# Six weight chunks kept in the ring from the halo into head pair 0's job, and x loads issued between a window's units, in a hybrid decoder layer on eight cores

## The chip, the cores and the metric

The kernel runs on 8 cores of one Trainium2 chip. Every core runs the same program on its own slice: half of one of four prompt sequences (4096 tokens) and 16 of 128 sample tokens. Each core has TensorE (PE), VectorE (DVE), ScalarE (ACT), GpSimd (POOL) and SyncE (SP); 16 DMA engines move data. The metric is the device time of the slowest core in microseconds.

## The reference, cut to what matters

```python
h = rms_norm(x)                                   # D = 1024
parts = split(einsum("ntd,de->nte", h, w_in))     # 8448 columns = 66 chunks of 128
# mixer A: groups g = 1, 2, 3 with (window, dilation) (128,1), (512,4), (2048,16), 8 heads of 64
q, k = rms_norm per head;  v as it is
o_g, lse_g = dilated_prompt(q, k, v, window, dil) # query t reads t - j*dil, j = 0 .. window/dil
o_a = sum_g softmax_g(lse) * o_g
# mixer B: 8 query heads, 2 kv heads, window 128, with sinks
mixed = sigmoid(g_a) * ((o_a * silu(z_a)) @ w_branch_a) + sigmoid(g_b) * ((o_b * silu(z_b)) @ w_branch_b)
y = x + mixed @ w_out
# besides: a decode step for the sample tokens, and updated key/value buffers (copies of the caches)
```

A query in a core's first 2048 tokens reads keys and values of up to 2048 tokens before the core's slice. The core computes these itself from `xh`, the 2048 tokens ahead: the **halo**.

## The kernel before, in words

The normalised, transposed activations of 2048 tokens (a **superblock**; a core has two, `NSB` = 2) lie in `xT`, in four windows of 512 tokens; those of the halo in `xTh`. Work on TensorE is cut into **units** (`MU`), in the list `M`. `norm_unit` is a projection of 512 tokens with one weight chunk (8 matmuls of 128x512), a square on ScalarE (`sq`), a block-ones matmul (`bonesB`) for the head sums, `Ln` and `Exp` on ScalarE (`nl`), and a multiply on VectorE. `v_unit` computes values with tokens on partitions (32 matmuls of 128x128), `silu_unit` the gate z. Units without matmuls carry loads and small steps.

Order of `M`:

1. head and halo: `p0_parts` loads a block of 128 tokens (`ld`, on SP's queue, into one of four buffers `XST`, shown as `rb`), squares and scales it (`p1`, ScalarE and VectorE), transposes it (`p2`, TensorE, `ps<-identB,rb`). Units for K and V of groups 3, 2, 1 of head pairs c = 0 to 3 and for mixer B follow; results are stored to `scr_kh`, `scr_vh`, `scr_kb`, `scr_vb` by POOL's queue. Blocks of the first superblock are woven in.
2. a job for each head pair c, keyed `("a", c)`, with both superblocks. For a superblock: K3 and Q3 of windows 0 to 2; K1, K2, V1, V2 of window 0; K3 and Q3 of window 3; V3; then Q1, Q2, ZA of window 0, and all seven of K1, K2, V1, V2, Q1, Q2, ZA for each of windows 1 to 3. In job 0 a window's part of `xT` is replaced after its last use by the second superblock's: four loads, then `p1` and `p2` as `side` units, at most three before each unit of the next window. Other jobs reload `xT` from `scr_x`.
3. mixer B's job, then the gates, the merge and the output.

Attention tiles (list `A`: scores, `Exp` to `expt`, mask multiply to `pt`, values) are run between units at a rate. Stores of the result of a window, `scr_ab<-ra`, go by SP's queue, and each waits for its tiles and for POOL's two multiplies.

The **ring** `WB` holds 12 weight chunks (shown as `rw`). A program goes through the chunks in order of first use: each takes the slot whose chunk has the earliest last use, and is loaded 16 units before its first use, or 2 units after the slot's last use if that is later. The key of a chunk is (phase, chunk), so that the halo's ("h", V1 of pair 0) and the job's (("a", 0), V1 of pair 0) are two loads of the same weights. The loads cast float32 to bf16 and are issued on POOL's queue, in program order with POOL's own work and its stores.

The second half of a `norm_unit` is deferred (`dfr`). The main loop runs it after the sixth matmul of the next unit, or, if the next unit has no matmuls, before that unit's `post`:

```python
        for n, p in enumerate(u.pe):
            p()
            if n == 5:
                for f in dfr:
                    f()
                dfr = []
        if u.post is not None:
            if not u.pe and dfr:
                for f in dfr:
                    f()
                dfr = []
            u.post()
```

`copyw` sets how much of the bulk copy of the caches (`sa<-ca`, HBM to HBM, on ACT's queue) a unit pays for: 0 for units keyed "h", 1 for keyed jobs.

Of the kernel before, what the change touches and what calls it, by code (L numbers as in the profile page):

```python
# [199 lines left out]
SBT = 2048  # L200
# [5 lines left out]
def CH_K(g, c): return 12 * (g - 1) + 4 + c  # L206
def CH_V(g, c): return 12 * (g - 1) + 8 + c
# [18 lines left out]
def build_program(NSB, NS, with_sample=True, with_copy=True):  # L226
# [118 lines left out]
    K3R, b_K3R = RC.many("k3r", 2, [128, SBT], BF16)  # L345
# [159 lines left out]
    def v_unit(ck, toks, tok_fn, rb, outs, nslot, flag=False, vout=None):  # L505

        bank = [None]
        n = len(toks)

        def mm(i, k):  # L510
            w, bw = Wt[ck]
            off, step = toks[i]
            S.op(PE, lambda e: e.matmul(PS[bank[0]][:, 128 * i:128 * i + 128], lhsT=tok_fn(k, off, step), rhs=w[:, k, :],
                                        start=(k == 0), stop=(k == 7)), reads=[bw] + rb, writes=[b_PS[bank[0]]])

        def grp(i, k0):
            if i == 0 and k0 == 0:
                bank[0] = rPJ.next()
            for k in range(k0, k0 + 4):
                mm(i, k)  # L520

        pe = [(lambda i=i, k0=k0: grp(i, k0)) for i in range(n) for k0 in (0, 4)]

        def post():
            b0 = bank[0]
            for slot, total, src, dsel in outs(PS[b0]):
                set_ones(slot, total, "flag" if flag else "one")
                if flag:
# [102 lines left out]
    def p0_pipe(parts):  # L631

        n = len(parts)
        out = []
        for i in range(n):
            seq = [MU(post=parts[j][0]) for j in ((0, 1, 2, 3) if i == 0 else (i + 3,)) if j < n]
            seq += [MU(post=parts[j][1]) for j in ((0, 1) if i == 0 else (i + 1,)) if j < n]
            seq.append(MU(post=parts[i][2]))
            out.append(seq)
        return out  # L640
# [5 lines left out]
    def store(q, out, in_, rb, wb):  # L646
        S.dma(q, lambda e: e.dma_start(out=out, in_=in_), reads=rb, writes=[wb], semowner=wb)
# [43 lines left out]

    first_blocks = [p0_parts(xh_d, 0, xTh, b_xTh, b) for b in range(16)] + [p0_parts(x_d, 0, xT, b_xT, b, 0) for b in range(16)]
    pipe = p0_pipe(first_blocks)
    head = []
    for w in range(4):
        for b in range(4 * w, 4 * w + 4):
            head += pipe[b]
        if w == 0:
            head.append(MU(post=late_consts))
        for c in (0, 1):  # L700
            head.append(norm_unit(("h", CH_K(3, c)), 512, xw(xTh, w), [b_xTh[w]], 5, [(ALL, K3R[c][:, 512 * w:512 * w + 512], b_K3R[c])]))
            if w == 3:
                then(head[-1], lambda c=c: store(POOL, scr_kh[2][c], K3R[c], [b_K3R[c]], b_scrk[2][c]))
    hal = []
    for c in range(4):
        sl = c % 2
        if c >= 2:
            for w in range(4):
                hal.append(norm_unit(("h", CH_K(3, c)), 512, xw(xTh, w), [b_xTh[w]], 5, [(ALL, K3R[sl][:, 512 * w:512 * w + 512], b_K3R[sl])]))
            then(hal[-1], lambda c=c, sl=sl: store(POOL, scr_kh[2][c], K3R[sl], [b_K3R[sl]], b_scrk[2][c]))  # L710
        for r0 in range(0, 16, 4):
            hal.append(v_unit(("h", CH_V(3, c)), [(r, 16) for r in range(r0, r0 + 4)], xtok(xTh), b_xTh, v_outs(V3S[sl], r0, 4, 16), [], flag=True))
        then(hal[-1], lambda c=c, sl=sl: store(POOL, scr_vh[2][c], V3R[sl], [b_V3R[sl]], b_scrv[2][c]))
        hal.append(norm_unit(("h", CH_K(2, c)), 512, xw(xTh, 3), [b_xTh[3]], 3, [(ALL, K2R[sl], b_K2R[sl])]))
        then(hal[-1], lambda c=c, sl=sl: store(POOL, scr_kh[1][c], K2R[sl], [b_K2R[sl]], b_scrk[1][c]))
        hal.append(v_unit(("h", CH_V(2, c)), [(1536 + r, 4) for r in range(4)], xtok(xTh), [b_xTh[3]], v_outs(V2S[sl], 0, 4, 4), [], flag=True))
        then(hal[-1], lambda c=c, sl=sl: store(POOL, scr_vh[1][c], V2R[sl], [b_V2R[sl]], b_scrv[1][c]))
        hal.append(norm_unit(("h", CH_K(1, c)), 128, xlast(xTh), [b_xTh[3]], 1, [(ALL, K1R[sl][:, 0:128], b_K1R[sl])]))
        then(hal[-1], lambda c=c, sl=sl: store(POOL, scr_kh[0][c], K1R[sl][:, 0:128], [b_K1R[sl]], b_scrk[0][c]))
        hal.append(v_unit(("h", CH_V(1, c)), [(SBT - 128, 1)], xtok(xTh), [b_xTh[3]], v_outs(V1S[sl], 0, 1, 4), [], flag=True))  # L720
        then(hal[-1], lambda c=c, sl=sl: store(POOL, scr_vh[0][c], V1R[sl][:, 0:1, :], [b_V1R[sl]], b_scrv[0][c]))

    def kb_dup(s0, s1, cols):
# [5 lines left out]
    then(hal[-1], lambda: (store(POOL, scr_kb[0], K1R[2][:, 0:128], [b_K1R[2]], b_scrkb), store(POOL, scr_kb[1], K2R[2][:, 0:128], [b_K2R[2]], b_scrkb)))  # L729
    hal.append(v_unit(("h", CH_BV), [(SBT - 128, 1)], xtok(xTh), [b_xTh[3]], vb_outs([V1S[2], V2S[2]], 0, 1), [], flag=True))  # L730
    then(hal[-1], lambda: (store(POOL, scr_vb[0], V1R[2][:, 0, :], [b_V1R[2]], b_scrvb), store(POOL, scr_vb[1], V2R[2][:, 0, :], [b_V2R[2]], b_scrvb)))
    M += head + weave(hal, sum(pipe[16:], [])) + [MU(post=xs_prep)]
    b_ovA = b_O3 + b_q3 + b_QR + b_SZ + b_AS
    M.append(MU(post=lambda: [inherit(b, b_xTh) for b in b_ovA]))
# [132 lines left out]
    for c in range(4):  # L867
# [12 lines left out]
        for s in range(NSB):  # L880
# [68 lines left out]
            for w in range(4):  # L949
                gw = 4 * s + w  # L950
                cu, pv_ = sl(gw + 1), sl(gw)
                us, q1, q2, zi = w0 if w == 0 else window_units(w)
                place(us[4:] if w == 0 else us)
                assert not side
                after = len(M) + 1
                fin = finish_a(gw, w, c, zi)
                for h in (0, 1):
                    started = [False]
                    band_tiles(after, c, h, K1S[cu], V1S[cu], K1S[pv_], V1S[pv_], 384, 3, [b_QR[q1]], QR[q1], started)
                    dil_tiles(after, c, h, 4, 4, K2S[cu], 0, K2S[pv_], 0, V2S[cu], 0, V2S[pv_], 0, [b_QR[q2]], QR[q2], 0,  # L960
                              lambda r: (lambda ps: strided(ps, r, 4, 128)), started, fin(h))
                qz_rd[("q", q1)] = qz_rd[("q", q2)] = qz_rd[("z", zi)] = len(A) - 1
                if gw == 0:
                    M += sample_proj(k, [f(g, c) for g in (1, 2) for f in (CH_K, CH_V, CH_Q)] + [CH_ZA(c)])
                nxt = gw + 4 if s < NSB - 1 else gw - 4 * (NSB - 1)
                if c == 0 and s < NSB - 1:
                    assert not side
                    ps = [p0_parts(x_d, SBT * (s + 1), xT, b_xT, b, 4 * (s + 1)) for b in range(4 * w, 4 * w + 4)]
                    M += [MU(post=p[0]) for p in ps]
                    side = [MU(post=ps[0][1]), MU(post=ps[1][1])]  # L970
                    for i in range(4):
                        side.append(MU(post=ps[i][2]))
                        if i + 2 < 4:
                            side.append(MU(post=ps[i + 2][1]))
                else:
                    M.append(xload(nxt))
# [632 lines left out]
```

How the kernel before makes its waits and increments, by code:

```python
                def body(eng):  # L172
                    waited = {}
                    for i, rec in enumerate(self.streams[eng_name]):
                        for d in rec["deps"]:
                            if d.kind == "e":
                                sem, v = self.esem[d.a], val[(d.a, d.b)]
                            else:
                                sem, v = d.a, d.b
                            k = id(sem)
                            if waited.get(k, 0) >= v:
                                continue
                            waited[k] = v
                            eng.wait_ge(sem, v)
                        if rec["fn"] is None:
                            continue
                        ins = rec["fn"](eng)
                        if rec["dma"] is not None:
                            ins.then_inc(rec["dma"][0], 16)
                        elif rec["needed"]:
                            ins.then_inc(self.esem[eng_name], 1)
```

## Time and profile before

| | |
|---|---|
| median of 3 runs | 2293.25 us (2286.2 to 2364.95) |
| the profiled execution, its own time | 2286.36 us |
| its span (slowest core, core 6) | 2284.7 us |
| spans of the eight cores | 2268.4 to 2284.7 us |
| PE busy | 1885.7 us (83%) |
| DVE, ACT, POOL busy | 1256.1, 1223.1, 430.2 us |
| mean granted TensorE clock of core 6 | 0.917 |

Times in the profile are microseconds from the span's start. A row of the timeline names start, length, engine, output<-input, count, and in brackets how long the engine sat idle just before and what it waited for. The clock is given as a share of full speed (1.0 is 2.4 GHz, 0.5 is 1.2 GHz). SPq, POOLq and ACTq rows are issues of DMAs.

### The profile page before, as it was taken

The numbers are of one execution on the slowest core, as the hardware profiler recorded it, in microseconds if no ns is written. First come the engines' busy times: TensorE is split into PE (matmuls) and PEld (weight loads), VectorE is DVE, ScalarE is ACT, GpSimd is POOL, SyncE is SP. The second block draws the span as 40 slices with busy tenths as digits, with TensorE's granted clock in tenths as the row PEclk, the third lists the DMA queues.
The fourth block names the chain that finished last, engine by engine and source line by source line (L and its number), as shares of the span: only waits on it lengthen the run. The fifth ranks groups of instructions, "written<-read, shape, count | busy, mean of one in ns | idle before, by whom it ended". The sixth has DMA issues, their size and how long they took to land.

```text
span 2284.7 us, 43874 instructions; the slowest of 8 cores (2268.4 to 2284.7 us)
## 1 busy us (share of the span) xinstructions
PE 1885.7 (83%) x14352; PEld 1075.0 (47%) x14352; DVE 1256.1 (55%) x1948; ACT 1223.1 (54%) x2190; POOL 430.2 (19%) x519
## 2 busy tenths in 40 slices
PE   3676676799698987989869898877786999999995
PEld 1453453465465554655545554433343445444442
DVE  3454255455355563555625555576576577677773
ACT  3544365577376873768737686786798211111110
POOL 0032101112112131121311212322222111111111
PEclk8798888899899998999979998799898999999998
DMA  6498753489655896659965598679555658777764
GB/s 174 127 227 205 147 163 108 146 175 182 161 173 152 187 172 184 152 144 190 170 164 169 140 193 176 142 155 178 137 155 134 175 172 234 221 211 208 195 184 132
DMA packets 133998, 389.20 MB, mean 170 GB/s; under 512 B 15488, under 2 KB 87696, under 8 KB 129520
## 3 DMA queue, kind: packets, MB, share of 16 engines
q10 hardware_dynamic: 5680, 178.06, 31.6%
q1 hardware_dynamic: 97024, 119.95, 19.2%
q0 software_dynamic: 31072, 88.39, 18.6%
q8 instruction: 120, 1.97, 0.4%
q14 instruction: 102, 0.84, 0.2%
HBM read 363.23 MB, written 230.06 MB: 260 GB/s over the span
## 4 chain that ended last, share of the span: by engine, by line
PE 56%; ACT 13%; DMA 11%; issue 8%; DVE 7%; POOL 1%; ACTq 1%; another core or an unknown queue 1%; SPq 0%; DVEq 0%; POOLq 0%
PE ps L53 56%; ACT nl L53 6%; DMA xT<-scr_x 4%; DMA sa<-ra 3%; ACT sq L53 2%; ACT expt L53 2%; DMA rw<-win 2%; DVE pt L53 2%; ACT ld L53 2%; ACT rb L53 1%; DVE tt L53 1%; DVE ra L53 1%; DVE rd L53 1%; DMA rb<-xh 1%; DVE rb L53 1%
## 5 line engine op out<-in xcount | busy, mean ns | idle before, releaser
L53 PE MATMUL ps<-xT,rw 128*128 128x512 bf16 x2496 | 658.9, 399 | 38.1 <-DMA xT<-scr_x 34.4
L53 DVE TENSOR_TENSOR pt<-expt,mask 128x512 bf16<-128x512 f32 x512 | 386.5, 769 | 265.9 <-ACT expt L53 241.9
L53 ACT ACTIVATE expt<-ps 128x512 f32<-128x512 f32 x576 | 333.3, 596 | 130.8 <-PE ps L53 113.0
L53 PEld LDWEIGHTS ps<-xT,rw 128*128 128x128 bf16 x2496 | 248.3, 104 | 287.2 <-issue 82.7
L53 PE MATMUL ps<-ra,rd 64*128 64x128 bf16 (+2 forms) x1792 | 281.9, 281 | 24.7 <-ACT expt L53 12.7
L53 ACT ACTIVATE sq<-ps 128x512 bf16<-128x512 f32 x257 | 149.3, 581 | 240.7 <-PE ps L53 240.6
L53 PE MATMUL ps<-rw,xT 128*128 128x128 bf16 x3328 | 238.6, 234 | 20.1 <-DMA rw<-win 13.4
L53 ACT ACTIVATE nl<-ps,epsS 128x512 f32<-128x512 f32 x257 | 175.1, 681 | 148.3 <-PE ps L53 144.5
L53 PEld LDWEIGHTS ps<-rw,xT 128*128 128x128 bf16 x3328 | 226.8, 124 | 29.3 <-issue 23.2
L53 PEld LDWEIGHTS ps<-ra,rd 64*128 64x128 bf16 (+1 forms) x1792 | 127.8, 103 | 197.4 <-issue 132.4
L53 ACT ACTIVATE nl<-nl 128x512 f32<-128x512 f32 (+1 forms) x321 | 200.8, 626 | 29.5
L53 PE MATMUL ps<-pt,rd 128*128 128x128 bf16 (+1 forms) x1280 | 189.1, 279 | 29.9 <-DVE pt L53 7.7
L53 PE MATMUL ps<-sq,bonesB 128*128 128x512 bf16 x257 | 99.7, 388 | 125.3 <-ACT sq L53 109.1
L53 POOL COPY ra<-sq 128x512 bf16<-128x512 bf16 x64 | 59.1, 924 | 661.4 <-DVE sq L53 651.9
L53 POOL TENSOR_TENSOR ld<-ld,ra 128x512 f32<-128x512 f32 x64 | 73.9, 1154 | 477.5 <-ACT ld L53 425.4
L53 PE MATMUL ps<-xT,rc 128*128 128x512 bf16 x640 | 150.9, 383 | 4.2 <-ACT nl L53 2.4
L53 PEld LDWEIGHTS ps<-pt,rd 128*128 128x128 bf16 x1280 | 102.0, 109 | 91.2 <-issue 75.5
L53 ACT ACTIVATE rw<-rw 128x8 f32<-128x8 f32 x64 | 13.3, 208 | 243.8 <-DVE rw L53 243.8
L53 POOL TENSOR_TENSOR ra<-tt,ld 64x512 bf16<-64x512 f32 (+1 forms) x96 | 137.4, 1431 | 15.5 <-DVE tt L53 1.5
L53 PE MATMUL ps<-rw,rb 128*128 128x512 bf16 (+1 forms) x576 | 123.7, 358 | 8.5 <-DVE rw L53 8.4
L53 DVE SCALAR_TENSOR_TENSOR rd<-ps,qkgS,nl 128x512 bf16<-128x512 f32 (+2 forms) x90 | 65.0, 723 | 90.4 <-ACT nl L53 89.9
L53 PE MATMUL ps<-identB,rb 128*128 128x128 bf16 (+1 forms) x392 | 39.3, 261 | 90.6 <-DVE rb L53 55.9
(134 smaller groups left out, 2209.4 us busy)
## 6 DMA issues: line engine op xcount, KB each, us to landing
xT<-scr_x SPq DMA_DIRECT2D x40, 1024.0 KB, 12.0
sa<-ca ACTq DMA_DIRECT2D x32, 1020.0 KB, 9.1
ra<-ca POOLq DMA_DIRECT2D x48, 512.0 KB, 6.5
rw<-win POOLq DMA_DIRECT2D x78, 256.0 KB, 17.2
rb<-x SPq DMA_DIRECT2D x32, 512.0 KB, 5.2
rb<-xh SPq DMA_DIRECT2D x16, 512.0 KB, 8.3
scr_x<-xT POOLq DMA_DIRECT2D x8, 1024.0 KB, 8.6
scr_ab<-ra SPq DMA_DIRECT2D x64, 128.0 KB, 5.4
```

The source lines that it names most:

```text
L53: return lambda eng: getattr(eng, name)(*args, **kwargs)
```

## The change

The units of the halo for head pair 0 (c = 0) take the key ("a", 0) in place of "h", so that the six chunks K3, V3, K2, V2, K1, V1 of pair 0 have their first use in the halo and their last in job 0: one load each, and the slot is held between. `copyw` is set to 0 for all units of head and halo, as it was. In job 0's first superblock, the four x loads of a window, which stood after the window's last unit, now stand after its Q1 unit.

```diff
+    hk = lambda c: ("a", 0) if c == 0 else "h"
     head = []
...
         for c in (0, 1):
-            head.append(norm_unit(("h", CH_K(3, c)), 512, xw(xTh, w), ...
+            head.append(norm_unit((hk(c), CH_K(3, c)), 512, xw(xTh, w), ...
...   (the same for every K and V unit of the halo's loop over c)
+    for u in head + hal:
+        u.copyw = 0
     M += head + weave(hal, sum(pipe[16:], [])) + [MU(post=xs_prep)]
...
                 us, q1, q2, zi = w0 if w == 0 else window_units(w)
-                place(us[4:] if w == 0 else us)
+                us = us[4:] if w == 0 else us
+                n_first = 1 if w == 0 else 5
+                place(us[:n_first])
                 assert not side
+                if c == 0 and s < NSB - 1:
+                    ps = [p0_parts(x_d, SBT * (s + 1), xT, b_xT, b, 4 * (s + 1)) for b in range(4 * w, 4 * w + 4)]
+                    M += [MU(post=p[0]) for p in ps]
+                place(us[n_first:])
                 after = len(M) + 1
...
                 if c == 0 and s < NSB - 1:
-                    assert not side
-                    ps = [p0_parts(x_d, SBT * (s + 1), xT, b_xT, b, 4 * (s + 1)) for b in range(4 * w, 4 * w + 4)]
-                    M += [MU(post=p[0]) for p in ps]
                     side = [MU(post=ps[0][1]), MU(post=ps[1][1])]
```

POOL's queue from the end of the halo to V3 of job 0, before. `scr_kh`, `scr_vh`, `scr_kb`, `scr_vb` are stores of halo keys and values, `rw<-win` weight loads; the first `rw` x2 is BK, BV; the next two x1 are K3 and Q3 of pair 0; x2 is K1, K2; x3 is V1, V2, V3; then Q1, Q2 and ZA.

```order
L53 DMA scr_kh<-rc 128x2048
L53 DMA rw<-win 128x1024 x2
L53 DMA scr_x<-xT 1024x1x512
L53 DMA scr_vh<-rc 128x3072
...
L53 DMA rw<-win 128x1024
L53 DMA scr_kh<-rd 128x128
L53 DMA rw<-win 128x1024
...
L53 DMA rw<-win 128x1024 x2
L53 DMA scr_x<-xT 1024x1x512
L53 DMA rw<-win 128x1024 x3
L53 COPY ra<-sq 128x16x32
L53 DMA rw<-win 128x1024 x2
```

The same stretch after:

```order
L53 DMA rw<-win 128x1024
L53 DMA scr_x<-xT 1024x1x512
L53 DMA scr_vh<-rc 128x3072
L53 DMA rw<-win 128x1024
...
L53 DMA scr_x<-xT 1024x1x512
L53 COPY ra<-sq 128x16x32
L53 DMA rw<-win 128x1024
L53 COPY ra<-sq 128x16x32 x2
L53 DMA rw<-win 128x1024
L53 COPY rd<-onesB 128x4x64
L53 DMA rw<-win 128x1024
```

Six loads are gone (K3, K1, K2, V1, V2, V3). BV comes after the store `scr_vh<-rc`, 10 units ahead of its use where it was 16. Of the three that are left near the job's start, Q1 stands where it stood (after the first `COPY ra<-sq`, the strided copy of Q3 of window 0), Q2 after the third such copy, and ZA after the first `COPY rd<-onesB`.

PE's queue in window 0 of job 0, around the unit of Q1; `-` is before, `+` after. `ps5<-sq3,bonesB` is the block-ones matmul of Q1, `ps1<-xT,rw` the unit of Q2, `ra,rc` are scores of attention tiles. The other three windows have the same piece.

```order
 L53 MATMUL ps3<-ra,rc 128x128 x4
 L53 MATMUL ps4<-ra,rc 128x128 x4
-L53 MATMUL ps1<-xT,rw 128x512 x6
 L53 MATMUL ps5<-sq3,bonesB 128x512
-L53 MATMUL ps1<-xT,rw 128x512 x2
+L53 MATMUL ps1<-xT,rw 128x512 x8
 L53 MATMUL ps3<-ra,rc 128x128 x4
```

The block-ones matmul of Q1 comes ahead of all eight matmuls of Q2 and no longer after the first six. ACT and DVE keep their order throughout.

SP's queue in the first superblock of job 0, before and after:

```order
 L53 DMA rb<-x 128x1024 x12
+L53 DMA scr_ab<-ra 128x512
+L53 DMA rb<-x 128x1024 x4
 L53 DMA scr_ab<-ra 128x512 x2
-L53 DMA rb<-x 128x1024 x4
-L53 DMA scr_ab<-ra 128x512
```

The twelve loads of windows 0 to 2 stand first in both. The four of window 3 stood behind two result stores, and now stand behind one.

## Rows read from the trace of the kernel before

**Rows 1.** Costliest groups, whole span: busy us, mean ns; idle before, releasers

```profile
L53 PE MATMUL ps<-xT,rw 128*128 128x512 bf16 x2496 | 658.9, 399 | 38.1 <-DMA xT<-scr_x 34.4
...
L53 PE MATMUL ps<-rw,xT 128*128 128x128 bf16 x3328 | 238.6, 234 | 20.1 <-DMA rw<-win 13.4
```

**Rows 2.** Timeline, PE and POOL, start of job 0

```profile
213.42 1.73 POOL L53 DMA_DIRECT2D rw<-win  x3
...
224.60 1.06 POOL L53 DMA_DIRECT2D rw<-win  x2
...
233.55 0.59 PE L53 MATMUL ps<-xT,rw 128*128 128x512 bf16 x2
233.75 1.10 POOL L53 COPY ra<-sq 128x512 bf16<-128x512 bf16 x1 [3.56 <-DVE sq L53]
...
242.30 2.72 PE L53 MATMUL ps<-rw,xT 128*128 128x128 bf16 x24 [8.16 <-DMA rw<-win]
...
251.52 3.56 PE L53 MATMUL ps<-rw,xT 128*128 128x128 bf16 x32 [5.22 <-DMA rw<-win]
...
258.59 1.65 PE L53 MATMUL ps<-rw,xT 128*128 128x128 bf16 x24
```

**Rows 3.** Stretches: us, PE, PEld, DVE, ACT, POOL busy, PEclk, DMA share, GB/s

```profile
212.00:234.00 22.00, 19.00 (x79) 7.29 (x79) 4.73 (x7) 11.54 (x20) 7.05 (x12) 0.88 0.94 225
...
242.00:246.00 4.00, 3.70 (x33) 3.45 (x33) 0.00 (x0) 0.40 (x1) 0.00 (x0) 0.50 1.46 254
```

**Rows 4.** DMA issues of 211:215, 224.5:225, 520:600: KB, median us to landing

```profile
rw<-win POOLq DMA_DIRECT2D x5, 256.0 KB, 28.6
rw<-win POOLq DMA_DIRECT2D x1, 256.0 KB, 30.9
rw<-win POOLq DMA_DIRECT2D x9, 256.0 KB, 16.9
```

**Rows 5.** Timeline of SP's queue: x loads and result stores of job 0

```profile
211.30 124.42 SPq L53 DMA_DIRECT2D rb<-x  x12
371.89 29.43 SPq L53 DMA_DIRECT2D scr_ab<-ra  x2
401.55 2.39 SPq L53 DMA_DIRECT2D rb<-x  x4
```

**Rows 6.** Timeline, ACT and PE, after window 3 of the first superblock

```profile
396.13 0.63 ACT L53 ACTIVATE ld<-ld 128x512 f32<-128x512 f32 x1
...
406.30 1.06 ACT L53 ACTIVATE rb<-rb 128x1024 bf16<-128x1024 f32 x1 [9.54 <-DMA rb<-x]
...
409.77 1.01 PE L53 MATMUL ps<-identB,rb 128*128 128x128 bf16 x8 [18.85 <-ACT stat L53]
```

**Rows 7.** Timeline, PE and ACT, window 0 around Q1's unit, and one later block-ones matmul

```profile
270.22 1.89 PE L53 MATMUL ps<-xT,rw 128*128 128x512 bf16 x8
...
272.21 0.60 ACT L53 ACTIVATE sq<-ps 128x512 bf16<-128x512 f32 x1 [9.74 <-PE ps L53]
272.70 1.57 ACT L53 ACTIVATE expt<-ps 128x512 f32<-128x512 f32 x3
272.75 1.47 PE L53 MATMUL ps<-xT,rw 128*128 128x512 bf16 x6
...
373.24 0.58 PE L53 MATMUL ps<-sq,bonesB 128*128 128x512 bf16 x1 [4.52 <-ACT sq L53]
```

**Rows 8.** Timeline, POOL and PE, end of the halo

```profile
188.19 0.56 POOL L53 DMA_DIRECT2D scr_vh<-rc  x1 [0.98 <-DVE rc L53]
...
196.84 0.61 PE L53 MATMUL ps<-rw,ra 128*128 128x128 bf16 x8
...
206.35 0.54 POOL L53 DMA_DIRECT2D scr_kb<-rd  x1 [6.07 <-DMA scr_kb<-rd]
...
212.22 0.36 PE L53 MATMUL ps<-identB,rb 16*128 16x16 bf16 x8 [10.30 <-DVE rb L53]
```

**Rows 9.** The chain of waits, at the end of job 0: start us, us, what

```profile
544.43 48.59 DMA xT<-scr_x
```

More of the change, by code:

```diff
@@ L700, in build_program @@
         for c in (0, 1):
-            head.append(norm_unit(("h", CH_K(3, c)), 512, xw(xTh, w), [b_xTh[w]], 5, [(ALL, K3R[c][:, 512 * w:512 * w + 512], b_K3R[c])]))
+            head.append(norm_unit((hk(c), CH_K(3, c)), 512, xw(xTh, w), [b_xTh[w]], 5, [(ALL, K3R[c][:, 512 * w:512 * w + 512], b_K3R[c])]))
             if w == 3:
@@ L708, in build_program @@
             for w in range(4):
-                hal.append(norm_unit(("h", CH_K(3, c)), 512, xw(xTh, w), [b_xTh[w]], 5, [(ALL, K3R[sl][:, 512 * w:512 * w + 512], b_K3R[sl])]))
+                hal.append(norm_unit((hk(c), CH_K(3, c)), 512, xw(xTh, w), [b_xTh[w]], 5, [(ALL, K3R[sl][:, 512 * w:512 * w + 512], b_K3R[sl])]))
             then(hal[-1], lambda c=c, sl=sl: store(POOL, scr_kh[2][c], K3R[sl], [b_K3R[sl]], b_scrk[2][c]))
         for r0 in range(0, 16, 4):
-            hal.append(v_unit(("h", CH_V(3, c)), [(r, 16) for r in range(r0, r0 + 4)], xtok(xTh), b_xTh, v_outs(V3S[sl], r0, 4, 16), [], flag=True))
+            hal.append(v_unit((hk(c), CH_V(3, c)), [(r, 16) for r in range(r0, r0 + 4)], xtok(xTh), b_xTh, v_outs(V3S[sl], r0, 4, 16), [], flag=True))
         then(hal[-1], lambda c=c, sl=sl: store(POOL, scr_vh[2][c], V3R[sl], [b_V3R[sl]], b_scrv[2][c]))
-        hal.append(norm_unit(("h", CH_K(2, c)), 512, xw(xTh, 3), [b_xTh[3]], 3, [(ALL, K2R[sl], b_K2R[sl])]))
+        hal.append(norm_unit((hk(c), CH_K(2, c)), 512, xw(xTh, 3), [b_xTh[3]], 3, [(ALL, K2R[sl], b_K2R[sl])]))
         then(hal[-1], lambda c=c, sl=sl: store(POOL, scr_kh[1][c], K2R[sl], [b_K2R[sl]], b_scrk[1][c]))
-        hal.append(v_unit(("h", CH_V(2, c)), [(1536 + r, 4) for r in range(4)], xtok(xTh), [b_xTh[3]], v_outs(V2S[sl], 0, 4, 4), [], flag=True))
+        hal.append(v_unit((hk(c), CH_V(2, c)), [(1536 + r, 4) for r in range(4)], xtok(xTh), [b_xTh[3]], v_outs(V2S[sl], 0, 4, 4), [], flag=True))
         then(hal[-1], lambda c=c, sl=sl: store(POOL, scr_vh[1][c], V2R[sl], [b_V2R[sl]], b_scrv[1][c]))
-        hal.append(norm_unit(("h", CH_K(1, c)), 128, xlast(xTh), [b_xTh[3]], 1, [(ALL, K1R[sl][:, 0:128], b_K1R[sl])]))
+        hal.append(norm_unit((hk(c), CH_K(1, c)), 128, xlast(xTh), [b_xTh[3]], 1, [(ALL, K1R[sl][:, 0:128], b_K1R[sl])]))
         then(hal[-1], lambda c=c, sl=sl: store(POOL, scr_kh[0][c], K1R[sl][:, 0:128], [b_K1R[sl]], b_scrk[0][c]))
-        hal.append(v_unit(("h", CH_V(1, c)), [(SBT - 128, 1)], xtok(xTh), [b_xTh[3]], v_outs(V1S[sl], 0, 1, 4), [], flag=True))
+        hal.append(v_unit((hk(c), CH_V(1, c)), [(SBT - 128, 1)], xtok(xTh), [b_xTh[3]], v_outs(V1S[sl], 0, 1, 4), [], flag=True))
         then(hal[-1], lambda c=c, sl=sl: store(POOL, scr_vh[0][c], V1R[sl][:, 0:1, :], [b_V1R[sl]], b_scrv[0][c]))
```

## The prediction

> **What bounds the kernel now.** I read the costliest groups first. TensorE is busy 83% of the span, and its two projection groups sit idle for little: the 128x512 projections 38.1 us, of which 34.4 us for `xT` reloads at the ends of jobs, and the value projections (128x128) 20.1 us, of which 13.4 us for weights `rw<-win` [rows 1]. So no single engine or transfer is the bound all through; the time is TensorE's work plus pauses, and a pause that goes shortens the span unless another takes its place. The waits then tell where the 13.4 us are: the timeline has both at the start of job 0, 8.16 us ahead of V1 and 5.22 us ahead of V2 [rows 2]. The queue of SP and the timeline of ACT show the second place that the change touches: ACT sits idle 9.54 us for an x load of window 3, and TensorE's pause there is 18.85 us [rows 6].
>
> **The weights, the part that is removed.** Six loads go: K3, K1, K2, V1, V2, V3 of pair 0. V1 and V2 were issued at 213.42 with V3 [rows 2], and the five loads of that stretch took a median of 28.6 us to land [rows 4], where nine of the next job's took 16.9 us. V1 started at 242.30, V2 at 251.52. Once the chunks are resident, V1 follows the last matmul of K2, which ends at 233.55 + 0.59 = 234.14. From there to V3 (258.59) [rows 2] lies this work: V1 and V2, 32 matmuls each, at full speed 32/24 of 1.65 us = 2.2 us each; K3 and Q3 of window 3, 1.9 us each by Q1's row [rows 7]; one block-ones matmul or two, 0.4 us. That is 8.6 us, so V3 would start at 242.7, and the gain is 15.9 us: 13.4 us of waiting, and 2.5 us because the clock goes back. The rows for it: the granted clock is 0.88 over 212 to 234, while TensorE is busy, and 0.50 (1.2 GHz) over 242 to 246, after the pause [rows 3]; V2 took 3.56 us there [rows 2] against the 2.2 us above. What V1 and V2 need besides is done by then: `xT` was written before the job, and the slots' "ones" columns take POOL about 1 us behind the copy of 233.75. Gain **15.9 us**; bounds 13.4 (no clock) and 17.
>
> **The weights that are left, a wait that is added.** Q1, Q2 and ZA are still loaded there. Q1 keeps its place (issued 224.60), Q2 moves behind the third strided copy (233.75 + 1.10, so 234.9), ZA about a microsecond later [rows 2]. Their use comes earlier with the rest: Q1 at 270.22 - 15.9 = 254.3, Q2 at 272.75 - 15.9 = 256.8 [rows 7], ZA a unit and a tile later, some 2.7 us. So they have 29.7, 21.9 and about 23 us to land. Q1's load took 30.9 us before, behind five loads that are no longer there; 16.9 us is the median where the bulk copies run too [rows 4]. If all land within 17 to 22 us, nothing waits; if Q2 lands as Q1 did before, in 30.9 us, TensorE waits 9 us. Behind a TensorE that waits for Q2 all of window 0 is queued, ACT's squares and the tiles among it. I take **+1 us**, nearer to the median of the nine than to 30.9, since 5 of the 8 loads in that queue are gone and 225 GB/s [rows 3] moved there with them; bounds 0 and 9.
>
> The Trainium skill ("DMA: Bandwidth & Descriptors", section on the anatomy of a DMA on the SWDGE path) fits such a DMA as 2.0 us plus its bytes at 436 GB/s, an estimate of 3.2 us for 512 KB of float32. By that, no load here could have been late before, and none would be after; the trace's 28.6 and 30.9 us say that the fit is for a DMA alone. The same page (section "Issuing engines are not separate DMA queues") says that DMAs of all queues interleave on the same 16 engines. That speaks against the change: the bulk copies are issued by units done, so when V1 and V2 don't wait, the copies of the units behind them come some 16 us sooner and run beside Q2's and ZA's loads. By it, the 9 us above would be due and the gain of this part 7 us.
>
> **The end of the halo.** K3's reload of pair 0 stood in POOL's queue ahead of the stores `scr_kh<-rd`, `scr_vh<-rd` and `scr_kb<-rd`. TensorE's pause of 10.30 us before 212.22 goes back to POOL, which waits 6.07 us for the first `scr_kb` store to land before it can issue the second [rows 8]. One load less ahead of it in the same queue may shorten that: **-1 us**, bounds 0 and -6.07. BV is now issued behind the store of 188.19, at about 188.7, and used at 196.84, 8 us later [rows 8]. If it takes 16.9 us to land [rows 4], it is 9 us late, and the pause of 10.30 us, which comes behind it and doesn't hang on BV until POOL's second store, covers this; 0. Without the cover it would cost up to 9 us. The halo's chunks of pairs 2 and 3 now turn over in six slots; their lead stays 16 units. Later jobs get other slots with the same leads; 0.
>
> **The x loads.** For windows 0 to 2 nothing moves: the twelve loads stand first in SP's queue before and after, gated by their buffers, and their first was issued at 211.30 [rows 5], 71 us ahead of its use. The four of window 3 stood behind two result stores. SP took the first at 371.89, waited for the second's data, and issued the loads at 401.55 [rows 5]. Now they pass the second store. Their buffers are free once window 2's last block is scaled, which ACT and VectorE are at when TensorE waits at 373.24 [rows 7]; I take 375. So the loads land by 392 even if they take the 16.9 us of the weights [rows 4]. ACT is done with `ld` at 396.13 + 0.63 = 396.76 and would go on with the square of block 0 at once, not at 406.30: **-9.5 us** for it and for the transposes that follow 3.5 us behind (409.77) [rows 6]. The rest of the pause, 18.85 - 9.5 = 9.3 us, stays: TensorE waits for ACT's and VectorE's steps. Bounds: 0, if something else than the load is late at 396.76, and -10. The store that is passed waits for its own data anyway; its buffer isn't needed within the next two windows.
>
> **The flushed block-ones matmul.** A load unit without matmuls sets off the deferred half of Q1's unit. So TensorE needs `sq` right behind the tiles, not after six matmuls more (1.47 us). In window 0 the tiles end and Q2 begins at 272.75, `sq` ends at 272.81, and the bank is free once the first of three `expt` (0.5 us each, from 272.70) is read, at 273.3: a wait of 0.6 us [rows 7]. In windows 1 and 2 one tile lies between, and `sq` ends some 0.1 us behind it: 0.3 us each. In window 3 there are two tiles: nothing. Sum **+1.2 us**. The upper bound is the longest such wait in the trace, 4.52 us [rows 7], four times, 18 us; but there ACT worked on x blocks first, which none of these four has in front of it. Below nothing by at most 1 us, since ACT gets `nl` sooner.
>
> **Sum.** -15.9 + 1 - 1 - 9.5 + 1.2 = -24.2 us, on the profiled execution's own 2286.36 us: 2262. That execution is the low one of the runs shown; the median is 6.9 us above it. I take the middle of 2286.4 and 2293.25, 2289.8, as where an undisturbed median lies, and get 2265.6, rounded to **2265 us**.
>
> **Rivals.**
> 1. *The new wait eats the old one.* Q2 or ZA land in 30 us. For it: the bulk copies come sooner, and Q1's load took 30.9 us with most of the queue ahead of it already under way. Against: 5 of 8 queued loads are gone. It gives -24.2 + 8 = -16: 2274. Chance 0.17.
> 2. *The x loads don't help.* The pause at 391 to 409.8 is set by another engine and the load only came last. Against: ACT has nothing else between 396.76 and 406.30 [rows 6]. It gives -15: 2275. Chance 0.08.
> 3. *Given back at the end of the job.* The `xT` reload at 544.43 took 48.59 us to land and leads the chain there [rows 9]; TensorE's 34.4 us of `xT` waits [rows 1] are of this kind. If its landing is set by transfers that don't move with the program, the 24 us shrink to a few: 2285. Against: stores, copies and reloads are all issued by the program's progress, and all cores move alike. Chance 0.07.
> 4. *Slower.* The three remaining loads are starved by bulk copies that crowd in on them. To lose, Q2's flight must be longer than 21.9 + 24.2 = 46 us, against 30.9 us for Q1 before; at 50 us the time is 2294, at 60 us 2304. Chance 0.03.
> 5. *The change doesn't do what it says*: it does for the weights, six issues fewer on POOL; for the x loads it does for four of sixteen, which is in the sum.
>
> The forecast itself, 2257 to 2270, has the remaining 0.65. The range goes from the halo's bound and a low median (2286 - 32 = 2254) to rival 1 and 2 with a high median (2281), and leaves out rival 3, rival 4 and the tails of the rest. A measurement here tells about 2% (46 us) from no change, and no case but a disturbed one reaches this: faster by over 2% needs 2247 and has 0.02, slower by over 2% 0.01.
>
> **What the profile after would show.** No wait for `rw<-win` ahead of V1 and V2, V3 at about 242; Q1 at about 254; any remaining wait for weights ahead of Q2 or ZA (rival 1), with its landing time. Block-ones matmuls in the four places with idle times of 0 to 0.6 us. Four x loads issued near 358 (374 less 16), no wait of ACT for them, and TensorE's pause after window 3 at 9 to 10 us. The `xT` reload issued near 520 with the same 48 us. I would be wrong if the loads' landing times follow the bulk copies and not the queue they stand in.

## The result and the profile after

The changed kernel took 2280.08 us in the median of 12 runs (2270.88 to 2375.94), the kernel before 2294.09 us on the same chip (12 runs, 2280.44 to 2431.05). The ratio is 0.9951, with a 95% interval of 0.9927 to 0.9975: a gain of about 11 us (6 to 17), where 24 were forecast. The extreme maxima are of runs in which one die ran at a lower clock; the ratio leaves them out.

The profiled execution took 2283.45 us. Its slowest core is core 1. Below are the spans of its cores:

```profile
core 0: 2272.6 us, clock 0.923
core 1: 2281.8 us, clock 0.919
...
core 4: 2249.5 us, clock 0.925
...
core 6: 2265.6 us, clock 0.924
```

In the kernel before, the slowest was core 6 with a span of 2284.7 us; now core 6 takes 19 us less and core 1 decides. So the chip's time says less than one core's timeline, and most of what follows is read at fixed places of the first 410 us. In the groups of the page (core 1) the projections' idle time answers to [rows 1]:

```profile
L53 PE MATMUL ps<-xT,rw 128*128 128x512 bf16 x2496 | 660.4, 400 | 53.8 <-DMA xT<-scr_x 41.2
...
L53 PE MATMUL ps<-rw,xT 128*128 128x128 bf16 x3328 | 230.7, 230 | 6.8 <-DVE rc L53 6.7
```

The weight wait of the 128x128 group is gone, and its busy time is 7.9 us lower. But the 128x512 group idles 15.7 us more (of that 6.8 us for `xT` reloads, on another core than before). What TensorE waits for in all, core 1 (us in total, times, longest):

```profile
PE ps L53 <- DMA xT<-scr_x: 41.2, 3, 15.7
...
PE ps L53 <- DMA rw<-win: 15.1, 3, 7.7
```

So there are still weight waits. The first (7.69 us, at 202.93) is BV's in the halo. The other two are new. TensorE's timeline of core 6, the core of [rows 2] and [rows 7], from V3 to the first transposes of the next x blocks:

```profile
240.80 1.67 PE L53 MATMUL ps<-rw,xT 128*128 128x128 bf16 x24
...
255.63 0.38 PE L53 MATMUL ps<-sq,bonesB 128*128 128x512 bf16 x1 [0.62 <-ACT expt L53]
255.86 1.89 PE L53 MATMUL ps<-xT,rw 128*128 128x512 bf16 x8
257.68 0.46 PE L53 MATMUL ps<-ra,rc 64*128 64x128 bf16 x4
258.07 0.40 PE L53 MATMUL ps<-pt,rc 128*128 128x128 bf16 x4
266.61 2.72 PE L53 MATMUL ps<-xT,rw 128*128 128x512 bf16 x6 [8.14 <-DMA rw<-win]
...
278.03 1.01 PE L53 MATMUL ps<-identB,rb 128*128 128x128 bf16 x8 [1.78 <-DVE rb L53]
```

V1 and V2 no longer wait, and V3 begins at 240.80 where it began at 258.59. Then TensorE waits 8.14 us ahead of ZA's matmuls. On core 1 it waits 4.25 us ahead of Q2 and 3.13 us more ahead of ZA, on the other six cores 7.2 to 9.2 us ahead of ZA alone. The granted clock of core 6 around it (us, PE, PEld, DVE, ACT, POOL busy, PEclk, DMA share, GB/s), to be set beside [rows 3]:

```profile
250.00:258.00 8.00, 6.64 (x75) 4.18 (x74) 3.67 (x9) 3.43 (x7) 0.00 (x0) 1.00 0.86 139
262.00:266.00 4.00, 0.00 (x0) 0.00 (x0) 0.00 (x0) 0.00 (x0) 0.00 (x0) 0.68 0.02 4
266.00:271.00 5.00, 4.39 (x17) 1.71 (x18) 0.00 (x0) 1.06 (x2) 0.00 (x0) 0.58 0.00 0
```

TensorE worked at full speed up to the wait; in the wait the clock fell, and the six matmuls behind it took 2.72 us, at a granted clock of 0.58 over 266:271 (on core 1, 0.50 over 260:265, the lower level of 1.2 GHz). The price of this weight pause is the pause and that, as it was in the old place. The loads that it waits for are these two issues of POOL, core 6 (start, us on the engine):

```profile
222.82 0.56 POOL L53 DMA_DIRECT2D rw<-win  x1
...
233.03 0.54 POOL L53 DMA_DIRECT2D rw<-win  x1
...
233.90 0.53 POOL L53 DMA_DIRECT2D rw<-win  x1
```

The first is Q1's, the second and third are Q2's and ZA's. The DMA view of core 6 over 232:238 has what the 16 engines did:

```profile
DMA packets 80, 1.15 MB, mean 191 GB/s; under 512 B 16, under 2 KB 16, under 8 KB 64
...
q10 hardware_dynamic: 32, 1.05, 100.1%
q0 software_dynamic: 48, 0.10, 17.6%
...
rw<-win POOLq DMA_DIRECT2D x2, 256.0 KB, 22.9
```

q10 is the queue of the bulk copies, q0 that of the weights. Of the 80 packets 16 are over 8 KB. They are the copies' data, 64 KB each, one on each engine; the other 16 of q10 are under 512 bytes. Each of the large ones took 6.0 us (100.1% of 6 us; the view counts a packet's whole time where it begins). In these 6 us the weights got 0.10 MB.

The 22.9 us is the median of two loads, and neither took it. The same view, asked for Q2's issue alone (233:233.6) and then for ZA's alone (233.8:235):

```profile
rw<-win POOLq DMA_DIRECT2D x1, 256.0 KB, 13.3
...
rw<-win POOLq DMA_DIRECT2D x1, 256.0 KB, 32.6
```

Q2 landed in time. ZA was issued 0.9 us behind it and took 19 us longer. Read one by one like this, ZA took 31.7 to 34.1 us on all eight cores. Q2 took 13.1 to 15.2 us on seven and 27.1 us on core 1, the one core that waits for it.

The other part of the change, the x loads of window 3. SP's queue on core 6, to be set beside [rows 5], and then TensorE's pause on the same core, beside [rows 6]:

```profile
363.94 0.33 SPq L53 DMA_DIRECT2D scr_ab<-ra  x1
364.46 3.12 SPq L53 DMA_DIRECT2D rb<-x  x4
393.55 32.96 SPq L53 DMA_DIRECT2D scr_ab<-ra  x2
```

```profile
382.06 0.61 PE L53 MATMUL ps<-pt,rd 128*128 128x128 bf16 x4
392.60 1.01 PE L53 MATMUL ps<-identB,rb 128*128 128x128 bf16 x8 [9.93 <-DVE rb L53]
```

The loads stand ahead of the second store, and the pause fell from 18.85 to 9.93 us.

### The profile page after: what moved, and what is told of

Same layout as the page of the kernel before. It is cut to its first block, busy times and chain, and to the rows that moved or that the text cites. A ratio compares the mean times of both kernels' runs of the same rounds, so it can differ in the third digit from the quotient of the medians.

```text
span 2281.8 us, 43850 instructions; the slowest of 8 cores (2249.5 to 2281.8 us)
## 1 busy us (share of the span) xinstructions
PE 1882.5 (83%) x14352; PEld 1068.9 (47%) x14352; DVE 1256.7 (55%) x1948; ACT 1222.8 (54%) x2190; POOL 427.7 (19%) x513
## 3 DMA queue, kind: packets, MB, share of 16 engines
q10 hardware_dynamic: 5680, 178.06, 33.4%
q0 software_dynamic: 30208, 86.82, 18.7%
## 4 chain that ended last, share of the span: by engine, by line
PE 56%; ACT 14%; DMA 9%; issue 9%; DVE 7%; ACTq 1%; another core or an unknown queue 1%; SPq 1%; POOL 1%; DVEq 0%; POOLq 0%
PE ps L53 56%; ACT nl L53 6%; DMA sa<-ra 3%; ACT sq L53 2%; ACT expt L53 2%; DMA xT<-scr_x 2%; ACT ld L53 2%; DMA rw<-win 1%; DVE pt L53 1%; DVE tt L53 1%; ACT rb L53 1%; DVE ra L53 1%; DVE rd L53 1%; SPq L53 1%
## 5 line engine op out<-in xcount | busy, mean ns | idle before, releaser
L53 PE MATMUL ps<-rw,xT 128*128 128x128 bf16 x3328 | 230.7, 230 | 6.8 <-DVE rc L53 6.7
L53 PEld LDWEIGHTS ps<-rw,xT 128*128 128x128 bf16 x3328 | 219.2, 122 | 15.2 <-issue 8.5
L53 ACT ACTIVATE rw<-rw 128x8 f32<-128x8 f32 x64 | 13.3, 208 | 243.8 <-DVE rw L53 243.8
L53 PEld LDWEIGHTS ps<-sq,bonesB 128*128 128x128 bf16 x257 | 25.4, 99 | 187.0 <-issue 173.9
## 6 DMA issues: line engine op xcount, KB each, us to landing
xT<-scr_x SPq DMA_DIRECT2D x40, 1024.0 KB, 12.5
```

The costliest lines, as they stand in the source:

```text
L53: return lambda eng: getattr(eng, name)(*args, **kwargs)
```

## The experiments

Landmarks make them comparable. For each kernel the table has, as medians over the eight cores of one profiled execution, in us from the start of the core's span: the start of job 0 (the 16x16 transposes), V3's first matmul, and the first x transposes behind window 0 and behind window 3, and then the waits of TensorE for `rw` between 205 and 300 us, smallest to largest core. All of it is read from the timelines. Ratios are to the kernel before on the same chip, with 95% intervals.

```
kernel                job 0   V3     win. 0  win. 3  rw waits    ratio
before                211.4  256.8   284.1   408.7   9.7 to 16.5
before, again         211.9  256.7   283.5   408.1   9.4 to 14.7  1.001  [0.999, 1.0031]
after                 210.1  239.9   277.3   393.2   7.2 to 9.2   0.9951 [0.9927, 0.9975]
after, again          210.4  240.6   276.7   392.1   1.5 to 8.5   0.9926 [0.9896, 0.9957]
weights only          209.8  240.0   267.3   392.1   0 to 8.6     0.990  [0.9861, 0.9938]
x loads only          211.3  256.4   284.4   399.1   9.3 to 15.3  0.995  [0.9921, 0.9979]
Q1, Q2, ZA early      211.0  241.3   269.3   386.0   0 to 4.8     0.9886 [0.9851, 0.9921]
copies later          210.4  240.6   268.0   383.4   0            0.9907 [0.9878, 0.9936]
lead restored         210.7  240.6   269.0   385.3   0 to 2.8     0.9913 [0.9882, 0.9945]
"small packets"       210.4  240.4   275.6   391.5   0 to 8.4     0.9928 [0.9903, 0.9952]
interleaved rows      209.9  239.9   267.4   384.4   0            0.989  [0.9852, 0.9927]
lead + interleaved    210.1  240.0   267.5   384.5   0            0.9898 [0.9849, 0.9946]
early + interleaved   210.2  240.1   267.8   384.8   0            0.9902 [0.9872, 0.9931]
five held             212.3  241.7   278.4   394.0   5.6 to 8.2   0.993  [0.9905, 0.9955]
```

### Each part alone

**The weights alone**, with the x loads issued where they were before:

```diff
-                place(us[:n_first])
...
-                    M += [MU(post=p[0]) for p in ps]
-                place(us[n_first:])
+                place(us[4:] if w == 0 else us)
...
                 if c == 0 and s < NSB - 1:
...
+                    M += [MU(post=p[0]) for p in ps]
```

> The changed kernel with the x loads back behind each window's last unit; the six weight chunks stay in the ring. Theory (parts add; the weights lose V1's and V2's wait and gain one for Q2 and ZA): V3 of job 0 some 17 us sooner than before, a new wait of 7 to 9 us ahead of ZA, so -7 us from there to window 3, the 9.5 us wait of ACT for the x loads stays, and -7 us at the end of the superblock; ratio to before near 0.997. Rival (the weights are worth all of the gain and the x loads nothing): ratio 0.995, as the whole change. Rival (given back at the end of the job): ratio 1.00.

Measured 0.990, 2272.68 us against 2292.46. The expected wait of 7 to 9 us came on one core: on six no wait for weights is left, on the other two 2.4 and 8.6 us; window 0 is left 16.8 us earlier than before. This says that the weights' part is worth what the step forecast, but only while the x loads aren't moved: on seven of eight cores the new wait of 7 to 9 us comes from the two parts together. POOL's queue on core 1 shows where the difference is:

```profile
221.33 1.10 POOL L53 DMA_DIRECT2D rw<-win  x2
225.35 1.10 POOL L53 COPY ra<-sq 128x512 bf16<-128x512 bf16 x1 [2.92 <-DVE sq L53]
226.39 0.53 POOL L53 DMA_DIRECT2D rw<-win  x1
```

Q2 is issued with Q1, and ZA at 226.4; in the changed kernel, same core, Q2 is at 233.4 and ZA at 234.2. A load is placed 16 entries of `M` ahead of its first use, and the four x-load entries, which have no matmuls, count as four of the 16. They used up Q2's and ZA's lead without giving it any time.

**The x loads alone**, the weights as before:

```diff
-                place(us[4:] if w == 0 else us)
+                us = us[4:] if w == 0 else us
+                n_first = 1 if w == 0 else 5
+                place(us[:n_first])
...
+                    M += [MU(post=p[0]) for p in ps]
+                place(us[n_first:])
...
-                    M += [MU(post=p[0]) for p in ps]
```

> The kernel before with only the x loads moved; all 76 weight loads are there. Theory: V1's and V2's waits of 13 us stay, ACT no longer waits for window 3's x loads, -9.5 us from there on; the four early block-ones matmuls cost 1 us; ratio near 0.996. Rival (the pause after window 3 is set by another engine): 0 us. Rival (given back at the xT reload): -9 at window 3 and 0 at the end.

Measured 0.995, 2278.13 us. Nothing moves up to window 0 (+0.3 us), and window 3's transposes come 9.6 us sooner: the 9.5 us of the forecast.

### The new wait: when the loads are issued, and what flies beside them

Two theories: the landing time follows the queue's load on POOL and the time of issue (the lead), or it follows the bulk copies.

**Q1, Q2 and ZA early.** All three at the start of job 0:

```diff
         at = max(fi + 2, first[ck] - 16)
+        if ck in ((("a", 0), CH_Q(1, 0)), (("a", 0), CH_Q(2, 0)), (("a", 0), CH_ZA(0))):
+            at = max(fi + 2, 150)
```

> The changed kernel with Q1, Q2 and ZA of pair 0 issued ahead of job 0 (near 211 us), before the bulk copies begin. Theory (their late landing, 27 to 34 us, comes from the bulk copies that are in flight from 220 us on): they land within 10 to 25 us, no wait ahead of Q2 or ZA, another -10 us (8 of waiting, 2 of clock) against the changed kernel at 280 us; ratio to before near 0.990. Rival (the three loads take 30 us wherever they stand): wait for ZA gone all the same, since they have 40 us; but landing times tell. Rival (given back at the end of job 0): 0.995.

Measured 0.9886, 2266.16 us. The wait falls to 0 on five cores and to 0.9 to 4.8 us on cores 1, 2 and 4; window 0 is left 8.0 us earlier than in the changed kernel, window 3 7.2 us. The early issue alone doesn't bring every load home. Q1 and Q2, read one by one, land in 12.9 to 23.8 us. ZA lands in 21.2 to 24.7 us on the five cores, but in 51.6 to 52.3 us on the three that wait for it, where up to 25 us were expected; this is core 2's (212.7:213.3):

```profile
rw<-win POOLq DMA_DIRECT2D x1, 256.0 KB, 51.9
```

On these cores ZA was still under way when the first bulk copy was issued, at 220 to 221 us; it was on the others too, and what sets the three apart isn't shown.

**The copies later.** The loads stay where the change puts them, and no bulk copy is released by the units of job 0 up to ZA's:

```diff
+    for u in M[n_hal:first[(("a", 0), CH_ZA(0))] + 1]:
+        u.copyw = 0
```

> The changed kernel with no bulk copy of the caches paid for by job 0's first units, up to ZA of window 0; the copies' bytes move to later units. Theory (bulk copies starve the weight loads): Q2 and ZA, issued where they were, land in under 12 us, no wait ahead of them, -10 us at 280 us against the changed kernel. Rival (the loads are slow for another cause: POOL, the x loads, the store of xT): landing 27 to 34 us and the wait of 7 to 9 us stay. What the denser copies cost later is open: 0 to 5 us.

Measured 0.9907, 2271.15 us. This is the run that decides. POOL issues the two loads on core 6 at 232.80 and 233.68, as late as in the changed kernel, and the DMA view over the same 232:238 of core 6 reads:

```profile
q0 software_dynamic: 288, 0.52, 54.5%
...
rw<-win POOLq DMA_DIRECT2D x2, 256.0 KB, 4.0
```

4.0 us in place of 22.9, and 4.5 in place of 30.6 on core 1; one by one, the two loads take 3.7 to 5.7 us on the eight cores. No core waits. TensorE of core 6, for the stretch shown above:

```profile
240.58 1.67 PE L53 MATMUL ps<-rw,xT 128*128 128x128 bf16 x24
...
255.72 1.89 PE L53 MATMUL ps<-xT,rw 128*128 128x512 bf16 x8
...
258.17 1.46 PE L53 MATMUL ps<-xT,rw 128*128 128x512 bf16 x6
...
267.99 1.01 PE L53 MATMUL ps<-identB,rb 128*128 128x128 bf16 x8 [1.78 <-DVE rb L53]
```

The transposes come at 267.99 instead of 278.03. Those 10.0 us are the price of the new wait: 8.14 us of waiting, and 1.9 us of half clock (2.72 against 1.46 us for the six matmuls, 0.63 against 0.38 and 0.95 against 0.59 for the next two rows).

Where the landing time goes can be read from the packets. The page's q0 had 31072 packets before and has 30208 after, six loads fewer: 144 per load, 9 on each of 16 engines. This is the DMA view of the changed kernel, core 6, over 233.9:266.5, from ZA's issue to its landing:

```profile
DMA packets 435, 4.76 MB, mean 146 GB/s; under 512 B 112, under 2 KB 112, under 8 KB 368
...
q10 hardware_dynamic: 144, 4.19, 72.0%
q0 software_dynamic: 288, 0.52, 15.9%
```

The 288 weight packets are Q2's and ZA's. 4.19 MB in packets of 64 KB are 64 packets, four on each engine. 72.0% of the 32.6 us is 23.5 us, 5.9 us for each of the four. So some 23 of ZA's 32.6 us are four of the copies' packets that pass on each engine. While they pass, no other packet begins, as the same view over 248:251 shows:

```profile
DMA packets 0, 0.00 MB, mean 0 GB/s; under 512 B 0, under 2 KB 0, under 8 KB 0
```

The Trainium skill ("DMA: Bandwidth & Descriptors", section on queues, rings and completion order) has such a rule: each DMA engine takes turns between the queues that have work, a whole packet at a time. The trace agrees with the whole packets. The turns one by one it doesn't show: each engine had 18 weight packets to four large and five small ones of the copies, whose queue isn't filled all the time. The same page's fit for such a DMA (section on the anatomy of a DMA on the SWDGE path), an estimate of 3.2 us, comes near the 4.0 us only here, where no copy flies.

**Lead restored.** 20 entries of `M` for Q2 and ZA, so that POOL's queue is that of the weights alone:

```diff
-        at = max(fi + 2, first[ck] - 16)
+        at = max(fi + 2, first[ck] - (20 if ck in ((("a", 0), CH_Q(2, 0)), (("a", 0), CH_ZA(0))) else 16))
```

> The changed kernel with Q2 and ZA of pair 0 issued 20 units ahead of their first use in place of 16, so that the four x loads put between Q1 and Q2 don't count: they are issued at about 223 and 228, as with the weights alone. Theory (the two parts don't add because the inserted units shorten the lead): 5 or more of 8 cores without a wait ahead of Q2 or ZA, -15 us at window 1 and -24 us at 410 against before, ratio near 0.990. Rival (the x loads themselves do the harm, by their place): as the changed kernel, -7 at window 1, 0.995.

Measured 0.9913, 2266.46 us. Q2 is issued 10 us sooner, with Q1, and ZA 6 us sooner. One by one, Q2 lands in 8.2 to 17.0 us and ZA in 11.0 to 33.3 us. The wait is 0 on seven cores and 2.8 us on core 1, whose ZA took the 33.3 us. Window 0 ends 8.3 us and window 3 7.9 us ahead of the changed kernel. So both theories have their part. Beside the copies, the lead that the x entries took makes the wait; without the copies the same late issue costs nothing. The restored lead is no safe distance: with the weights alone, issued at the same places, ZA took 40.1 us on core 0, the core with the 8.6 us.

**Smaller packets, first try**, 64 or 255 pieces of a contiguous copy where there were 16 or 15:

```diff
-                    o = 16 if nr % 16 == 0 else (15 if nr % 15 == 0 else 1)
+                    o = 64 if nr % 64 == 0 else (255 if nr % 255 == 0 else 1)
```

> The changed kernel with the bulk copies cut into smaller contiguous pieces: rows of 16 KB (64 to a copy of 256 rows) and of 4 KB (255 to a copy of 255 rows) in place of 64 KB and 68 KB; bytes and places are the same. Theory (weight packets wait in turn behind one large bulk packet each, some 3 us): Q2 and ZA, issued where they were at 233, land in 6 to 15 us and not in 23 to 31, their wait of 7 to 9 us goes, the xT reloads of 43 to 48 us at the job ends come down by a third or more, and with them part of TensorE's 34 to 41 us of xT waits: 15 to 35 us below the changed kernel, ratio to before 0.98 to 0.99. Rival (it is the bytes of the copies, not the size of their pieces): landing times stay, ratio 0.995. Rival (small pieces are slower to move, 4 KB above all): worse, 1.00.

Measured 0.9928, 2268.98 us. The edit did not do what it says: the page has the same packets.

```profile
q10 hardware_dynamic: 5680, 178.06, 30.6%
```

It is one more run of the changed kernel, and reads like one (window 0 at 275.6, waits up to 8.4 us).

**Interleaved rows.** Each of the 16 pieces takes every 16th row, so that no two rows of a piece adjoin:

```diff
-                    bulk.append((ca_d[g][n, r:r + nr, :].rearrange("(o i) c -> o (i c)", o=o),
-                                 sa_d[g][n, r - 1:r - 1 + nr, :].rearrange("(o i) c -> o (i c)", o=o)))
+                    bulk.append((ca_d[g][n, r:r + nr, :].rearrange("(i o) c -> o i c", o=o),
+                                 sa_d[g][n, r - 1:r - 1 + nr, :].rearrange("(i o) c -> o i c", o=o)))
```

> The changed kernel with the bulk copies' rows dealt out in turn (row 0, 16, 32, ... to the first piece, and so on), so that no two rows in a row are contiguous and no packet can be over 4 KB; same bytes, same number of copies. The earlier try left the packets as they were (5680 of 178 MB, 31 KB each), so it tested nothing. Theory (a weight packet waits behind one large bulk packet in turn): the copy queue's packet count goes up to 40,000 or more, Q2 and ZA, issued at 233, land in 5 to 12 us, no wait ahead of them, xT reloads at the job ends under 30 us; ratio 0.975 to 0.99. Rival (bytes in flight count, not the size of the packets): landing stays at 20 to 30 us, ratio 0.993. Rival (4 KB packets move less per second, and the copies themselves take longer): landing longer, ratio over 1.

Measured 0.989, 2264.22 us (before 2284.87). Page, and the DMA view over 232:238 of core 1:

```profile
q10 hardware_dynamic: 44016, 178.06, 33.4%
```

```profile
DMA packets 208, 0.57 MB, mean 95 GB/s; under 512 B 18, under 2 KB 18, under 8 KB 208
...
q0 software_dynamic: 103, 0.21, 50.1%
q10 hardware_dynamic: 105, 0.36, 40.6%
...
rw<-win POOLq DMA_DIRECT2D x2, 256.0 KB, 12.7
```

Over the whole kernel these are the same bytes in the same share of the engines (33.4% on both pages), in packets of 4 KB on average; in the stretch shown none is over 8 KB. Q2 and ZA land in 12.7 us (median of the two) with the copies beside them, one by one in 6.9 to 10.3 and 13.2 to 17.1 us over the eight cores, and the wait is 0 on all of them. It isn't that fewer bytes were copied meanwhile: over 220:260 on core 1 the copies moved 5.43 MB, 5.70 MB in the changed kernel. That the size of the copies' packets sets how long these weight loads take is thereby shown; a smaller packet did not cost the copies anything that the time shows. The other part of the expectation failed: the `xT` reload at the end of job 0 was to come under 30 us and took 41.0 us on core 6 and 50.0 us on core 1.

**Both together**, with the lead or with the early issue:

> The kernel with the lead of Q2 and ZA restored, with the interleaved rows too. Theory: as the previous one or slightly better (0.970 to 0.988), because with short landing times the lead of 16 or 20 units makes no difference. Rival (packet size is nothing): 0.991, as with the lead alone.

> Q1, Q2 and ZA issued ahead of job 0, and the bulk copies' rows interleaved: the two ways to take the weights' wait away together. Theory: each takes away the same wait, so together they give no more than one, -24 to -26 us at 410 against before; ratio 0.987 to 0.990. Rival (the short packets help elsewhere too): 0.985 or less.

0.9898 and 0.9902, 2263.22 and 2263.46 us, windows 0 and 3 at 267.5 and 384.5, 267.8 and 384.8. Nothing is added to the interleaved rows alone (267.4 and 384.4), since each edit takes away the same wait; the 0.988 or less that was expected with the lead was not reached.

### The halo, and how far two runs of one kernel agree

**Five held.** K3 of pair 0 is keyed for the halo again, so it is reloaded and BV is issued with BK:

```diff
-            head.append(norm_unit((hk(c), CH_K(3, c)), 512, xw(xTh, w), [b_xTh[w]], 5, [(ALL, K3R[c][:, 512 * w:512 * w + 512], b_K3R[c])]))
+            head.append(norm_unit(("h", CH_K(3, c)), 512, xw(xTh, w), [b_xTh[w]], 5, [(ALL, K3R[c][:, 512 * w:512 * w + 512], b_K3R[c])]))
```

> The changed kernel with five chunks held in place of six: K3 of pair 0 is loaded again ahead of job 0, as before, and BV is issued together with BK, 16 units ahead. Theory (the pause at the end of the halo hangs on POOL's two scr_kb stores, and BV's wait of 5 to 8 us lies inside it): BV's wait goes on all cores, job 0 starts within 1.5 us of the changed kernel's start, later by the microsecond that the K3 load ahead of the stores costs; ratio as the changed kernel, 0.993. Rival (BV's wait is on the path): job 0 starts 5 us or more sooner, 0.991.

Measured 0.993, 2266.25 us (before 2284.56). BV's wait (7.69 us on core 1 in the changed kernel) is gone, and job 0 still starts later than in the changed kernel, by 2.2 us and by 1.9 us against its repeat, a little more than the 1.5 us expected. BV's lateness was covered: on core 6 TensorE's wait of 6.60 us for BV and its pause of 6.00 us ahead of job 0 became one pause of 12.05 us. And the K3 load ahead of the stores costs some 2 us: POOL waits 7.73 us for the first `scr_kb` store to land, where it waited 5.90 us.

**Before again and after again**, the two kernels unchanged:

> The kernel before, unchanged, as a control: ratio 1.00, and how far a second profiled execution of the same program lies from the first at each place; I expect within 2 us up to 500 us and within 10 us on single cores behind it.

> The changed kernel, unchanged, on the same chip as the three others: ratio 0.995 if the first measurement holds, 0.990 if its distance to the weights alone was chance. Wait ahead of ZA of 7 to 9 us on all cores again if it comes from the issue's place.

1.001 for before; 0.9926 for after (2269.32 us). Up to window 3 the repeats agree within 1.1 us. At the end they don't. The repeat of before is 0.6 us ahead at window 3 by the table. Setting each ACT instruction beside the same one of the first profile of before, medians over the cores, it is 2.9 us ahead at 640 and 13.8 us at the end; the changed kernel is 12.5 us ahead at 640 and 14.3 us at the end in its first profile, 15.2 and 25.4 us in its second. So ten microseconds behind 640 us are within what one kernel differs from itself, and of the order of the gain.

## Why the prediction was wrong

**Weights removed, -15.9 us: right.** V3 was to start at 242.7 on core 6, the halo's gain left out, and starts at 240.80. In medians of the cores it comes 16.9 us sooner.

**Weights that are left, "I take +1 us": the step that failed.** It measured 10.0 us on core 6 (8.14 us of waiting, 1.9 us of clock), at the upper bound of the step, 9 us, and a little beyond, since the bound left out the clock. The medians say the same: 16.9 us ahead at V3, 6.8 us ahead behind window 0. The load that came late was ZA. The step gave it "about 23 us" to land; on core 6 it had 24.6 (233.90 to the 258.5 where TensorE began to wait) and took 32.6. Q2, for which the step feared 30.9 us, landed in 13.3 us, and only core 1 waited for it.

Two reasons fell. One is "nearer to the median of the nine than to 30.9, since 5 of the 8 loads in that queue are gone". The landing time doesn't follow the length of the queue that a load stands in, as the run with the copies moved away shows (4.0 us in place of 22.9, same issue time, same queue). A median was the wrong figure to take besides: the nine loads of [rows 4] took 8.9 to 23.9 us one by one, and one late load is enough for a wait. The other is the move of Q2 and ZA behind the third copy. The step had it correctly from the order, but gave it no price. In the run with the lead restored the wait is 0 to 2.8 us and with the weights alone 0 on six cores, where the changed kernel has 7.2 to 9.2.

The sentence on the Trainium skill in that step had the right result, 7 us for this part: 16.9 - 10 is that. The last line of the prediction names the failure, "if the loads' landing times follow the bulk copies and not the queue they stand in". It is rival 1, which had 0.17, its time 2274.

**Halo, -1 us: right**, 1.3 us in the medians. BV waits on all cores, as reckoned, and it is covered, as the run with five held shows.

**x loads, -9.5 us: right**, 8.7 us between window 0 and window 3 (from 6.8 to 15.5 us ahead) and 9.2 us in the repeat (7.4 to 16.6), and 9.6 us in the run with this part alone. The rest of the pause is 9.93 us where 9.3 us were forecast. The loads were issued at 364.46 on core 6, not near 358, and still landed in time: ACT goes from `ld` (387.87) to the first block's square (388.41) without a wait.

**Block-ones matmul, +1.2 us: right in size** where it was read: 0.62 us in window 0, for the `expt` that was named. Its sum over four windows wasn't measured by itself.

**Given back at the job's end (rival 3): not shown.** The reload of `xT` leads the chain in the changed kernel too (43.54 us at 536.39 on core 1), and with 4 KB packets beside it it takes 41.0 us on core 6 and 50.0 us on core 1. TensorE waits for `xT` 30.9 to 48.0 us on core 6 over the fourteen profiled executions, 36.8 in the repeat of before, without an order that goes with the edits. Whether some of the 16 us at window 3 is lost there can't be told from these runs: by the ACT instructions at 640 us about 3 us at most in either profile, and the repeat of before differs from the first by about as much.

**The time.** With the failed term at 10 in place of 1 the sum is -15 and the forecast 2275. The measured ratio, 0.9951, is 11 us (6 to 17), the repeat of the same kernel 0.9926, 17 us (10 to 24): the corrected sum lies in both intervals, the forecast's 24 us outside the first and at the edge of the second. The time itself, 2280.08, is within the range that was given, near its upper end of 2281; part of that is the kernel before, which took 2294.09 us in this set where the forecast started from 2289.8. Why the first set gives less than the repeat stays open. The rest of the sum holds up: without the failed term it is -25, and the four kernels that take the wait away one by one (Q1, Q2, ZA early; copies later; lead restored; interleaved rows) measured 20 to 26 us below before.

## What to carry to other kernels

When a wait for a load is taken away, ask what the next loads will fly beside, not how many stand in their queue: the other queues' packets on the same engines set the time. Where a program counts entries to place its prefetches, entries without work that are put between a load and its use shorten the lead without a trace in the diff of the loads; give the lead in time, or add the entries to it. Read the landing of each load and not the median of a group: 22.9 us stood for 13.3 and 32.6. And if a big copy has all the kernel's time to finish, cut it in pieces that don't adjoin: here it was worth as much as issuing the loads six to ten microseconds sooner, 0.989 against 0.9913, with intervals that overlap, and of the single edits it alone left no core waiting with the copies where they were.

## What was not expected of the hardware

- A weight load of 144 packets took 3.7 to 5.7 us without copies beside it. With the copies' 64 KB packets on the engines, 6 us each, it took 13.1 to 15.2 us (Q2, seven cores) or 31.7 to 34.1 us (ZA, issued 0.9 us later, all cores), and 52 us on three cores of the run with the early issue. With 4 KB packets the two took 6.9 to 10.3 and 13.2 to 17.1 us beside nearly the same bytes.
- Writing a contiguous copy as more pieces left the packets as they were (5680 both times); only rows that don't adjoin made them small (44016, 4 KB on average). The 31 KB that 178.06 MB over 5680 packets gives is a mean: in the stretch shown half of them are 64 KB and half under 512 bytes.
- A pause of TensorE of 8.14 us took the clock to the lower level for the 4 us of work behind it: 1.9 us more, 1.2 times the pause in all, as in the old place. For shorter pauses the rows differ: behind 2.80 us (lead restored, core 1) the six matmuls of ZA took 1.46 us, behind 3.12 us (early, core 2) 2.72 us.
